# Two-layer encoder trunk: the order of the projection blocks in the first mixer, and two edits around the routing

## The edit

In phase A the Fourier block is multiplied third, in place of the values. The value block comes last: its first half of tokens stands ahead of the scores, the products of its second half stand in two groups of four chunks, after the first and the second pair of sequence products of the Fourier part. The copies of the value block out of PSUM stand later in the order of ScalarE and VectorE, and the first transpose of probabilities waits for them. GpSimd scales the routing weights after the last head, not before the first. In the routing of each layer one product of 256 columns, which nothing reads, stands ahead of the wait for the copied logit parts; the wait for the constants moves ahead of it.

```diff
+        ORDER_A = (0, 1, 3, 2)
...
-            w_in, w_out, order = ((a["ev_w_in"], a["ev_w_out"], range(4)) if ph == "A"
+            w_in, w_out, order = ((a["ev_w_in"], a["ev_w_out"], ORDER_A) if ph == "A"
...
@@ gpsimd
+            for h in range(HEADS):
+                pool.wait_ge(s_rl, h + 1)
+                for t in range(TT):
+                    pool.tensor_scalar(P_a[:, h % 4, t], P_a[:, h % 4, t],
+                                       A["st"][:, 64 + 2 * h + t:65 + 2 * h + t], None, ALU.mult).then_inc(s_pn, 1)
+
             pool.wait_ge(s_load["route"], 128)
             pool.wait_ge(s_load["gmoe"], 32)
             each = w_route[:, 0:2 * DC * ROUTE].rearrange("p (k n) -> p k n", n=ROUTE)
             pool.tensor_tensor(each, each, g_dealt[:, 0:2 * DC].unsqueeze(2).broadcast_to([P, 2 * DC, ROUTE]),
                                ALU.mult).then_inc(s_rw, 1)
-
-            for h in range(HEADS):
-                pool.wait_ge(s_rl, h + 1)
-                for t in range(TT):
-                    pool.tensor_scalar(P_a[:, h % 4, t], P_a[:, h % 4, t],
-                                       A["st"][:, 64 + 2 * h + t:65 + 2 * h + t], None, ALU.mult).then_inc(s_pn, 1)
@@ scalar
-            for b in range(4):
-                act.wait_ge(used["A"], b + 1)
+            def copy_block(j):
+
+                b = ORDER_A[j]
+                act.wait_ge(used["A"], j + 1)
                 nc.scalar.activation(u_block(0, b), mbank(2 * b), ACT.Copy,
                                      scale=inv_rms(0)).then_inc(s_ua["A"], 1)
+
+            for b in range(3):
+                copy_block(b)
...
             exp_scores(2)
+            copy_block(3)
             copy_probsT(0)
@@ vector
-            for b in range(4):
-                dve.wait_ge(used["A"], b + 1)
+            def copy_block(j):
+
+                b = ORDER_A[j]
+                dve.wait_ge(used["A"], j + 1)
                 V.tensor_scalar(u_block(1, b), mbank(2 * b + 1), inv_rms(1), None,
                                 ALU.mult).then_inc(s_uv["A"], 1)
+
+            for b in range(3):
+                copy_block(b)
...
             row_max(3)
+            copy_block(3)
             row_max(4)
@@ tensor, moe
+                pe.wait_ge(s_load["cst"], 16)
+                mm(bank(7)[:, 0:2 * P], ident, cst[:, 0:2 * P])
                 pe.wait_ge(s_lpc, l + 1)
                 for t in range(TT):
                     last = mm(bank(4 + t)[:, 0:ROUTE], M["Ss"][:, t * P:(t + 1) * P], fold_r)
                 last.then_inc(s["logits"], 1)
-                pe.wait_ge(s_load["cst"], 16)
@@ tensor, phase A
-            dense_block("A", 2, xnT_of(0), 0)
+            dense_block("A", 2, xnT_of(0), 2)
             pe.wait_ge(s_qn, 2)
             for p in range(4):
                 two_chunks_T(mbank(p), p, qk_a).then_inc(s_qTp["A"], 1)
-            dense_block("A", 3, xnT_of(0), 2)
+
+            def values(t, chunks):
+
+                w = dense_slot("A", 3).rearrange("p (c n) -> p c n", c=DC)
+                for c in chunks:
+                    last = mm(bank(t), xnT_of(0)[:, c, t * P:(t + 1) * P], w[:, c, :], c == 0, c == DC - 1)
+                return last
+
+            pe.wait_ge(*arrived["A", 3])
+            values(0, range(DC))
             pe.wait_ge(s_qT["A"], 4)
...
                 if c == 0:
-                    pe.wait_ge(s_ua["A"], 4)
-                    pe.wait_ge(s_uv["A"], 4)
+                    pe.wait_ge(s_ua["A"], 3)
+                    pe.wait_ge(s_uv["A"], 3)
...
             def probs_T(h):
 
                 pe.wait_ge(s_pn, 2 * (h + 1))
+                if h == 0:
+                    pe.wait_ge(s_ua["A"], 4)
+                    pe.wait_ge(s_uv["A"], 4)
...
             scores(0)
             seq_dft(0)
             seq_dft(1)
+            values(1, range(DC // 2))
             scores(1)
             seq_dft(2)
             seq_dft(3)
+            values(1, range(DC // 2, DC)).then_inc(used["A"], 1)
             scores(2)
             probs_T(0)
             channel_dft(0)
```

## The computation

```python
def even_mixer(xn, w_in, q_gain, k_gain, rel_bias, w_out):      # first layer
    u = xn @ w_in                                               # (256, 1024) @ (1024, 2048)
    q, k, v, ub = jnp.split(u, [512, 1024, 1536], axis=-1)      # blocks 0, 1, 2, 3 of 512 columns
    q = rms_norm(heads(q), q_gain); k = rms_norm(heads(k), k_gain)
    a = neighbourhood_attention(q, k, heads(v), rel_bias)       # 8 heads of 64
    b = fourier_mix(ub)                                         # fft2(...).real over positions x 64 channels
    return jnp.concatenate([a, b], axis=-1) @ w_out

def hier_route(x2, w_rg, b_rg, w_re, b_re):                     # each layer, after the mixer
    pg = jax.nn.softmax(x2 @ w_rg + b_rg, axis=-1)              # 4 groups
    p_top, g_sel = lax.top_k(pg, 1)
    le = (x2 @ w_re + b_re).reshape(T, 4, 8)                    # 8 experts in each
    ...                                                         # top 2 of the chosen group

def reference(x, ...):
    for layer in range(2):
        x = x + (even_mixer if layer == 0 else odd_mixer)(rms_norm(x, ...), ...)
        x = x + hier_moe(rms_norm(x, ...), ...)                 # 32 experts, every weight is read
    return x
```

## Where the time went without the edit

| | |
|---|---|
| measured time, median of 3 | 1153.83 us (1152.7 to 1154.37) |
| time of the profiled execution | 1152.67 us |
| its span | 1150.4 us |
| mean granted clock of TensorE | 0.883 |
| PE busy | 873.0 us (76%) |
| DVE, ACT, POOL busy | 236.8, 168.7, 42.8 us |
| share of 16 DMA engines, queue q1 | 90.6% |
| chain that ended last, by engine | DMA 51%, PE 44%, DVE 2%, ACT 1% |

### Its profile

How to read it: one execution, slowest core, us unless ns; L and a number is a source line. 1 busy time by engine, 2 the same in 40 slices (tenths; PEclk the granted TensorE clock), 3 DMA queues, 4 the chain that set the end, 5 groups by cost and what they waited for, 6 DMA issues and landing times.

```text
span 1150.4 us, 20158 instructions
## 1 busy us (share of the span) xinstructions
PE 873.0 (76%) x9103; PEld 505.3 (44%) x9103; DVE 236.8 (21%) x777; ACT 168.7 (15%) x458; POOL 42.8 (4%) x48
## 2 busy tenths in 40 slices
PE   9999996656586757666899999986675685666576
PEld 4454563434344434333444556644342452434343
DVE  2350421111002111111234444211110111111111
ACT  2141210101011000101224232111010110101011
POOL 1651000000000000000000000000000000000000
PEclk9999997879889787888999999988787787878788
DMA  9983899999999999999992368999999999999996
GB/s 348 335 317 161 346 428 426 428 426 427 426 427 427 426 426 427 427 427 428 395 335 93 126 247 347 416 427 427 427 428 427 426 428 426 427 426 427 427 427 279
DMA packets 46261, 439.26 MB, mean 382 GB/s; under 512 B 4640, under 2 KB 5888, under 8 KB 21600
## 3 DMA queue, kind: packets, MB, share of 16 engines
q1 hardware_dynamic: 43632, 433.96, 90.6%
q0 software_dynamic: 1088, 2.97, 1.1%
q10 hardware_dynamic: 1456, 1.04, 0.3%
HBM read 436.91 MB, written 1.05 MB: 381 GB/s over the span
## 4 chain that ended last, share of the span: by engine, by line
DMA 51%; PE 44%; DVE 2%; ACT 1%; issue 1%; SPq 0%; POOL 0%; DVEq 0%
DMA mem<-in_moe_w_up 43%; PE psum L1344 39%; DMA mem<-in_moe_w_down 7%; PE psum L1484 2%; PE psum L1499 1%; PE psum L1476 1%; DMA mem<-in_ev_w_in 1%; PE psum L1365 0%; DVE mem L1141 0%; DVE mem L1145 0%; PE psum L1408 0%; DVE mem L995 0%; PE psum L1351 0%; ACT mem L675 0%; PE psum L1658 0%
## 5 line engine op out<-in xcount | busy, mean ns | idle before, releaser
L1344 PE MATMUL psum<-mem 128*32 128x256 f32 (+3 forms) x7114 | 669.4, 437 | 253.5 <-DMA mem<-in_moe_w_up 222.1
L1344 PEld LDWEIGHTS psum<-mem 128*32 128x32 f32 (+2 forms) x7114 | 345.9, 132 | 547.5 <-issue 452.4
L1042 DVE TENSOR_TENSOR mem<-psum,mem 128x128 f32<-128x128 f32 x62 | 18.1, 292 | 641.4 <-ACT mem L689 641.4
L689 ACT ACTIVATE mem<-psum 128x128 f32<-128x128 f32 x62 | 17.2, 278 | 516.3 <-PE psum L1344 516.3
L1484 PE MATMUL psum<-mem 32*128 32x256 f32 x1024 | 73.3, 400 | 2.9 <-ACT mem L695 1.9
L1344 PE MATMUL psum<-mem,x 128*128 128x128 f32 (+1 forms) x512 | 66.8, 293 | 7.2 <-DVE mem L995 3.7
L1344 PEld LDWEIGHTS psum<-mem,x 128*128 128x128 f32 x512 | 65.1, 210 | 8.8 <-DVE mem L995 4.5
L1484 PEld LDWEIGHTS psum<-mem 32*128 32x128 f32 x1024 | 46.2, 184 | 30.7 <-issue 23.4
L1003 DVE TENSOR_SCALAR mem<-cst,mem 128x128 f32<-128x128 f32 x124 | 37.2, 343 | 20.6 <-PE psum L1476 20.5
L695 ACT COPY mem<-psum 128x256 f32<-128x256 f32 x62 | 23.1, 372 | 96.8 <-PE psum L1344 96.8
L691 ACT COPY mem<-psum 128x256 f32<-128x256 f32 x62 | 23.1, 373 | 64.0 <-PE psum L1476 63.9
(11 more groups left out here) (180 smaller groups left out, 314.9 us busy)
## 6 DMA issues: line engine op xcount, KB each, us to landing
mem<-in_moe_w_gate SPq DMA_DIRECT2D x64, 2048.0 KB, 47.3
mem<-in_moe_w_up SPq DMA_DIRECT2D x64, 2048.0 KB, 47.7
mem<-in_moe_w_down SPq DMA_DIRECT2D x62, 2048.0 KB, 43.1
mem<-in_od_w_in SPq DMA_DIRECT2D x6, 2048.0 KB, 22.1
mem<-in_ev_w_in SPq DMA_DIRECT2D x3, 2048.0 KB, 19.5
mem<-in_ev_w_out SPq DMA_DIRECT2D x2, 2048.0 KB, 27.7
mem<-in_od_w_out SPq DMA_DIRECT2D x2, 2048.0 KB, 19.4
mem<-in_moe_w_down SPq DMA_DIRECT2D x2, 1536.0 KB, 42.1
```

Of the source, the lines that this page charges most:

```text
L689: nc.scalar.activation(M["sg"], bank(4)[:, 0:P], ACT.Silu).then_inc(s["silu"], 1)
L1042: link(V.tensor_tensor(M["h"], src, M["sg"], ALU.mult))
L1344: return nc.tensor.matmul(out_, lhsT, rhs, start=start, stop=stop)
```

## Expected

It took TensorE to set phase A's pace with few gaps, VectorE, ScalarE and GpSimd holding the chain from 67.87 to 82.05 us, then the experts' loads from 164.49 us. 1153.8 - 1.6 - 0.5 = 1151.7 us, range 1149.7 to 1154.0 us.

## On the chip

Change in run time: -0.14%.

The changed kernel takes 1151.76 us (median of 20 runs, 1149.7 to 1153.79), the kernel before 1152.72 us (median of 20, 1151.45 to 1154.76). The ratio is 0.9986, 95% interval 0.998 to 0.9992: a gain of 0.9 to 2.3 us, most likely 1.6 us. The ratio is not that of the two medians, which differ by 0.96 us.

The account below looks back on a forecast made before the run.

Parts of the forecast that it names:

- A microsecond won in phase A reaches the end: Phase A, before the experts' loads take over at 164.49 us: time won moves every later load and the end equally.
- The term of phase A: TensorE's idle waits ahead of the first and fourth transposes of probabilities, 1.8 us together, nearly all come back: -1.6 us.
- Late scaling and late slot off the path: Later scaling of routing weights is off the path; the value block's slot comes free about 5 us later, without harm.
- The unread product may hold the clock: Gather behind the routing: busier TensorE just ahead may keep the clock up, worth 1.2 us, chance near 0.4: -0.5 us.
- the product itself costs nothing: In the routing: the unread product stands in an idle wait of TensorE, so it adds no time.
- The strongest way to the other side: Clock drop in the first layer's gather and late value copies holding VectorE lose 1.2 and 1.5 us: about 1154.9 us.

## Looking back

### Why the prediction was right, and where a step of it missed

**The main cause.** The kernel became faster because half of the value products were put among the first heads, where TensorE had waited. From the first projection matmul to the transposes of x for the routing it took 106.93 us before and 105.54 us after: 1.39 us. The wait for GpSimd ahead of the first transpose of probabilities, 0.94 us, is gone, and the one ahead of the fourth shrank from 0.89 to 0.50 us; that is 1.33 us of the 1.39. The work did not become shorter: from the fourth transpose of probabilities (82.05 us before, 80.69 us after) to the transposes of x it is 34.72 us on both sides; the same products fill a gap. The change without its unread product had the same 105.54 us and took 1151.36 us, 0.2% (2.3 us) under the kernel before. The two blocks swapped without the split gave 106.93 us, the changed kernel with the routing weights scaled first 105.50 us. So neither the order of the two blocks nor the late scaling makes the gain. The copies of the value block moved with the split and were not tried late without it in an otherwise unchanged kernel; with the whole value block back ahead of the scores and the copies left late, the stretch was 110.22 us, so they do not make the gain either.

**A microsecond won in phase A reaches the end: held.** From the end of the first layer's gather to the point where the experts' loads take the chain it is 32.70 us before and 32.69 us after. From there to the end it is 985.9 and 986.7 us, and 984.9 to 986.7 us over all ten profiles, which is more scatter than the change is worth; that the gain arrives is shown by the medians, not by one profile. One detail was told wrong: behind phase A the chain is not TensorE's alone up to the loads, as VectorE's choice of experts holds it from 122.24 to 125.95 us in the kernel before. That stretch is as long after the change.

**The term of phase A, forecast -1.6 us: right, a little large.** Measured 1.39 us. The prediction said that not all of the 1.8 us of waits would come back, because the fourth transpose still hangs on the sixth head's maxima and on GpSimd; it still waits 0.50 us. The chain ahead of those maxima was not quite the one told: VectorE waited 0.97 us not for the third pair of scores itself but for the first transpose, behind those scores, which frees the buffer of the fifth head.

**Late scaling and late slot off the path: held.** With the scaling put back the stretch was the same within 0.04 us. The load into the value block's slot went out at 72.86 us, not 66.82 us, 6 us later where 5 us was forecast, and delayed nothing that the chain shows: the next pair went out 1 us sooner.

**The unread product may hold the clock, forecast -0.5 us: missed.** The prediction counted on a chance of 0.4 that the product of 256 columns which nothing reads, put into a wait of the routing, would keep TensorE's clock up in the gather behind it. In the changed kernel's profile the granted clock fell from 1.00 to 0.50 in both gathers, which took 5.20 and 5.08 us against 3.57 us at full clock. With the product alone, added to the kernel before, they took 5.20 and 5.07 us. That the product itself costs nothing held (11.46 us from the transposes of x to the gather with it, 11.45 us without), but a product of 256 columns in that place does not hold the clock. The falls even lay worse with it: in the three kernels with the product whose clock fell, the six gathers took 4.96 to 5.20 us; in the kernels without it the six that fell took 4.58 to 4.84 us. With the product the fall began between 0.6 us ahead of the gather and 0.1 us behind its start, without it 0.9 us or more ahead, so that more of it lay on the products before the gather. That the product moves the fall is not shown by so few. With two further products of 512 columns later in the routing all four gathers took 3.57 us, and the products cost 1.17 us each time by standing in the way. The Trainium skill, "TensorE: Matmul & The Clock Gate", section "What's actually happening", says that the unit which gates the clock watches in a free-running rhythm that does not start with the kernel, so that the point of change differs from run to run. The traces here agree that the point differs: in two executions of the kernel before, the clock of the second layer fell at about 709.8 and at about 706.7 us, 10.4 and 7.7 us behind the transposes of x. The rhythm itself no run here shows. Whether it falls at all differed too, between kernels with the same routing code: 5.20 and 5.08 us in the changed kernel and 3.57 and 3.57 us in one that differed only in GpSimd's order; 3.57 us in the first layer of the kernel before, twice, and 4.84 us with its two blocks swapped.

**Why the number came out at 1151.7 us all the same: by luck.** Two errors cancelled. The sum started from 1153.83 us, the median of 3 runs, and over 20 runs the kernel before takes 1152.72 us: 1.11 us too high. It then took off 2.1 us, where the medians differ by 0.96 us (the ratio's interval says 0.9 to 2.3 us). The strongest way to the other side, the clock falling in the first layer's gather too, did come true in the profiled execution: there phase A won 1.39 us and the gather lost 1.63 us, and one load of the second layer's experts took 33.03 us where the same load took 32.03 us before. It was the slowest of 20 runs. The late copies, the other half of that way, held nobody up in the changed kernel.

**The scatter.** A fall lengthened the gather itself by 1.0 to 1.6 us (4.58 to 5.20 us against 3.57 us) and the way from the transposes of x through the gather by 1.2 to 2.1 us (16.2 to 17.2 us against 15.03 us). The execution without any fall in the gathers (the changed kernel with the scaling first) took 1149.95 us, near the fastest of the changed kernel's 20, 1149.7 us; the changed kernel's profiled one, with two long falls, took 1153.79 us. Of the 3.8 us between the spans of these two, the two falls are 3.1 us and the later landing of the first load is 0.6 us; the stretches that wait for the experts' loads differ by 1.3 us one way in the first layer and 1.4 us the other way in the second. So falls can account for most of the scatter. This was not followed through all runs, as only the profiled ones show the clock at the gathers.

**Left open.** What the unread product does to the time. Alone it measured 0.12% under the kernel before (0.03% to 0.21%), almost as much as the whole change, though its one trace shows nothing shorter. With the new order the median was 0.4 us higher than that of the order without it (1151.76 against 1151.36 us, in different groups of runs), which would fit the gathers, which were longer with the product where the clock fell. One profile a kernel can't settle it, nor whether the product changes how often the clock falls.

### To carry to other kernels

Where two engines take turns at setting the pace, look for work of the first that nobody needs yet and put it into the turn of the second: the most it can give is the idle time that the first engine's timeline shows there, not the microseconds moved (7 us moved, 1.83 us idle, 1.39 us won). Move the copies behind such work only together with it; late copies without the early start made the stretch 3.3 us longer, about half of it by a fall of the clock behind the wait. When the gain looked for is smaller than what a fall of the clock costs in one execution, one execution's end time says nothing: read the length of the stretch that was changed, and the median of many runs.

### What the runs showed of the hardware

- In the changed kernel the granted clock fell from 1.00 to 0.50 for about 3.4 us in a gather of back-to-back matmuls that no wait interrupts. Ahead of it TensorE had done the routing: products of 32 and 36 columns with short waits, and sums of x whose instructions of 512 columns took 0.92 us each (3.68 us for four) at full clock, against 0.43 us in the projections (41.47 us for 96). These sums read x with a stride. In the execution in which the clock fell at about 706.7 us, inside the sums (704.20 to 707.88 us), they took the same 3.68 us. TensorE counts as busy nearly all the time ahead of the gather (waits of 0.22, at most 0.60 and 0.28 us), and the clock fell all the same.
- The fall differs between executions of the same kernel: in the kernel before it took about 3.4 us of the second layer in one and 6.8 us in the other, and cost 1.2 and 2.1 us up to the end of the gather, as much as the change or more.
- The stretch of phase A, 107 us with five engines in turn, repeated to 0.02 us in five profiles without the split and to 0.04 us in four with it, while the end of the kernel scatters by 3 to 4 us.
